# Seven half products for the gates' maps of the last six column blocks, with the final addition on GpSimd

**Trace summary.** One profiled execution on the slowest core, in us unless ns is written; L12 is line 12 of the kernel. 1 busy time (PEld: TensorE's weight loads), 2 busy tenths in 40 slices (PEclk: granted clock), 3 DMA queues, 4 the chain that ended last, 5 costly groups with the idle time before them and its releaser, 6 DMA issues.

```text
span 935.8 us, 16674 instructions; the slowest of 8 cores (934.7 to 935.8 us)
## 1 busy us (share of the span) xinstructions
PE 898.7 (96%) x5162; PEld 480.8 (51%) x5162; DVE 645.7 (69%) x901; ACT 430.2 (46%) x779; POOL 77.3 (8%) x115
## 2 busy tenths in 40 slices
PE   2899999999999999999999999999999999999996
PEld 1457868476877544444444444444444444444443
DVE  4797145588688646564557869695959796888857
ACT  4686257645577522222223362525343484434253
POOL 2121020100200111101000000000000000000000
PEclk9999999999999999999999999999999999999999
DMA  8984322220604598899849577575756666595914
GB/s 239 324 249 68 46 49 44 49 38 2 68 17 64 80 180 177 174 156 158 236 134 277 95 113 158 91 158 91 156 92 140 109 121 127 102 227 87 238 47 158
DMA packets 47941, 120.20 MB, mean 128 GB/s; under 512 B 22896, under 2 KB 22896, under 8 KB 41712
## 3 DMA queue, kind: packets, MB, share of 16 engines
q0 software_dynamic: 19328, 69.83, 45.0%
q1 hardware_dynamic: 28528, 49.29, 16.8%
HBM read 151.20 MB, written 16.78 MB: 179 GB/s over the span
## 4 chain that ended last, share of the span: by engine, by line
PE 89%; ACT 3%; issue 3%; DVE 2%; DMA 2%; DVEq 0%; SPq 0%; ACTq 0%; POOLq 0%
PE psf L533 23%; PE psf L788 20%; PE psf L841 18%; PE psf L577 8%; PE psf L581 6%; PE psf L588 3%; PE psf L798 3%; PE psf L611 1%; PE psf L659 1%; DMA arena<-w_in 1%; DMA arena<-xh 1%; PE psf L725 1%; ACT arena L912 1%; PE psf L653 1%; PE psf L673 1%
## 5 line engine op out<-in xcount | busy, mean ns | idle before, releaser
L533 PE MATMUL psf<-arena 128*128 128x512 bf16 x1024 | 221.7, 379 | 0.0
L788 PE MATMUL psf<-arena 128*128 128x512 bf16 x896 | 194.8, 379 | 0.7 <-ACT psf L1029 0.7
L841 PE MATMUL psf<-arena 128*128 128x512 bf16 x784 | 170.4, 379 | 0.0
L533 PEld LDWEIGHTS psf<-arena 128*128 128x128 bf16 x1024 | 100.0, 98 | 119.9
L788 PEld LDWEIGHTS psf<-arena 128*128 128x128 bf16 x896 | 87.5, 98 | 106.8 <-issue 1.6
L1304 DVE SCALAR_TENSOR_TENSOR arena<-psf,arena 128x512 f32<-128x512 f32 x184 | 128.5, 746 | 9.7 <-PE psf L798 5.8
L841 PEld LDWEIGHTS psf<-arena 128*128 128x128 bf16 x784 | 76.7, 98 | 92.5
L577 PE MATMUL psf<-arena 128*128 128x512 bf16 (+1 forms) x480 | 113.8, 378 | 4.3 <-DMA arena<-w_in 3.7
L1029 ACT ACTIVATE psf<-psf 128x512 f32<-128x512 f32 x60 | 33.3, 592 | 138.2 <-PE psf L788 93.8
L1270 DVE TENSOR_TENSOR arena<-psf,arena 128x512 f32<-128x512 f32 x64 | 44.0, 691 | 73.1 <-PE psf L533 73.1
L1018 ACT ACTIVATE arena<-psf 128x512 f32<-128x512 f32 x64 | 38.1, 597 | 118.4 <-PE psf L533 118.4
(11 more groups left out here) (109 smaller groups left out, 916.4 us busy)
## 6 DMA issues: line engine op xcount, KB each, us to landing
arena<-xh SPq DMA_DIRECT2D x48, 512.0 KB, 10.3
arena<-w_m POOLq DMA_DIRECT2D x24, 1024.0 KB, 10.3
arena<-w1t POOLq DMA_DIRECT2D x8, 2048.0 KB, 18.6
arena<-w_in POOLq DMA_DIRECT2D x20, 512.0 KB, 10.1
arena<-w_m POOLq DMA_DIRECT2D x16, 512.0 KB, 12.6
w1t<-arena SPq DMA_DIRECT2D x8, 1024.0 KB, 6.6
y<-arena SPq DMA_DIRECT2D x15, 512.0 KB, 3.3
arena<-w_m POOLq DMA_DIRECT2D x16, 256.0 KB, 15.0
```

The lines of the kernel that those rows point to most:

```text
L533: inst = pe.matmul(o, lhsT=l, rhs=r, start=i == 0, stop=i == len(pairs) - 1)
L788: inst = pe.matmul(o, lhsT=w1_part(wp, kc, 2 * g + x), rhs=MP[ps][mp][:, kc, :], start=opens and kc == 0, stop=kc == 3, skip_group_check=True)
L841: inst = pe.matmul(o, lhsT=HP[hp][:, f, q * 128:(q + 1) * 128], rhs=WP[wp][:, f, :], start=opens and f == 0, stop=f == 3, skip_group_check ...
```

**Starting point.**

- time, median of 3: 937.57 us
- profiled execution: time, span of the slowest core: 937.42 us, 935.8 us
- TensorE busy (matmuls): 898.7 us, 96% of the span
- VectorE busy: 645.7 us, 69%
- ScalarE busy: 430.2 us, 46%
- GpSimd busy: 77.3 us, 8%
- TensorE on the chain that ended last: 89%
- `dense` (L533) on that chain: 23%

**Task.**

```python
u = _rmsnorm(h, norm_mix_g[l])
z = jnp.einsum('bsd,dn->bsn', u, w_in[l])
q, k, v, pz, ga, gp = jnp.split(z, offs, axis=-1)      # ga, gp: 1,024 columns each
a = _attention_branch(q, k, v).astype(dt)              # 256 columns
p = _pool_branch(pz, w_pool_grp[l], pool_scale[l]).astype(dt)   # 768 columns
merged = (jax.nn.sigmoid(ga) * jnp.einsum('bsc,cd->bsd', a, w_att_out[l])
          + jax.nn.sigmoid(gp) * jnp.einsum('bsc,cd->bsd', p, w_pool_out[l]))
h = h + jnp.einsum('bsd,de->bse', merged, w_out[l])
m = _rmsnorm(h, norm_mlp_g[l])
hid = jnp.square(jax.nn.relu(jnp.einsum('bsd,df->bsf', m, w_mlp_in[l])))
h = h + jnp.einsum('bsf,fd->bsd', hid, w_mlp_out[l])
```

**Modification.** The first two column blocks (8 tiles) stay as they were. The last six become six steps, each of two column blocks (256 columns) and 1,024 tokens, in which each gate's map is cut into quarters over its 1,024 inputs, its tokens and its columns and is formed by seven half products of 4 matmuls, with sums of quarters of `uT` and of the gate weights made by VectorE ahead of them. Copies of partial results between banks are made by ScalarE (`gput_b`) and VectorE (`gput_d`). GpSimd makes the final addition of a tile (`merged_sum`) between its load requests. The W1 pieces are halved in size (16 in place of 8), and their loads and sums are spread anew; the loads of `w_out`, of h, of the MLP norm's gain and of the first W1 columns come at other places. The diff, cut to its core:

```diff
+GATE_ORDER = (("p1", "M11", "W11", "a", True), ("x", "S3", "T3", "d", True), ("v", "S2", "T2", "b", False),
+              ("p2", "M12", "W21", "a", False), ("u", "S1", "T1", "b", False), "11", ("y", "M22", "T4", "d", False),
+              "22", ("w", "S4", "W22", "b", False), "21", "12")
+MAP_BANKS = {"11": "e", "22": "a", "21": "e", "12": "a"}
+GATE_STEPS = 6
+PREP_AT = {("it", 2): (0, 1), ("it", 3): (2, 3), (0, "v"): (4, 5), (0, "21"): (6, 7), (1, "21"): (8, 9), (2, "v"): (10,),
+           (2, "12"): (11, 12), (3, "21"): (13,), (4, "v"): (14, 15)}
...
# pe_program
-            for j in range(8):
+            for j in range(2):
...
+            for n in range(GATE_STEPS):
+                jp, Tp = 1 + n // 2, n % 2
+                for item in GATE_ORDER:
+                    if isinstance(item, str):
+                        c, t = GATE_PARTS[item]
+                        j, T = 2 * jp + c, 2 * Tp + t
+                        es_, ts = slice(j * 128, (j + 1) * 128), slice(T * 512, (T + 1) * 512)
+                        dense(pe, ("gm", n, item, 0), [(wat[:, kc, es_], aT[:, kc, ts]) for kc in range(2)])
+                        dense(pe, ("gm", n, item, 1), [(Wc[:, m, es_], pooled[:, m, ts]) for m in range(6)])
+                        continue
...
+                    if name == "x":
+                        if jp == 1:
+                            pe.wait_ge(usum_done, 7 + Tp)
+                        if Tp == 0:
+                            pe.wait_ge(gsum_done, 8 * jp)
+                    for x in range(2):
...
+                        o = claim(pe, key)[:, 0:512]
+                        for kc in range(4):
+                            inst = pe.matmul(o, lhsT=WG[jp, x][wp][:, kc, :], rhs=UP[Tp][mp][:, kc, :],
+                                             start=opens and kc == 0, stop=kc == 3, skip_group_check=True)
...
-                if s % 4 == 0:
-                    pe.wait_ge(merged_done, 4 * 7 + s // 4 + 1)
+                if s % 8 == 0:
+                    pe.wait_ge(merged_done, 28 + s // 2)
# act_program
+            for n in range(GATE_STEPS):
+                for x in range(2):
+                    key = ("gput_b", n, x)
+                    full(act, ("gq", n, "p1", x))
+                    ps = claim(act, key)
+                    act.activation(out=ps[:, 0:512], in_=w512(psf[at["gq", n, "p1", x][0]]), func=AF.Copy).then_inc(ps_done[at[key][0]], 1)
+                gate_buffer_left(n, 2)
+                for x in range(2):
+                    key = ("gq", n, "x", x)
+                    act.activation(out=GS[6 + x], in_=w512(full(act, key)), func=AF.Copy).then_inc(ps_done[at[key][0]], 1)
+                sigmoids(n, "p2", "11")
+                for x in range(2):
+                    emptied(act, [("gq", n, "u", x)])
+                    act.activation(out=GS[6 + x], in_=GS[6 + x], func=AF.Sigmoid).then_inc(sig22_done, 1)
+                gate_buffer_left(n, 3)
+                sigmoids(n, "y", "21")
+                gate_buffer_left(n, 4)
+                sigmoids(n, "w", "12")
# dve_program
-            for it in range(32):
+            for it in range(8):
...
-                if it in PREP_AT:
-                    prep_sums(PREP_AT.index(it))
+                for n in PREP_AT.get(("it", it), ()):
+                    prep_sums(n)
+                if it == 2:
+                    gate_sums(1)
+                if it == 4:
+                    full(dve, ("pool", 5, 3))
+                    u_sum(0, "S1")
+                    u_sum(0, "S2")
+                elif it == 5:
+                    u_sum(0, "S4")
+                    u_sum(1, "S1")
+                elif it == 6:
+                    u_sum(1, "S2")
+                elif it == 7:
+                    u_sum(1, "S4")
+                    u_sum(0, "S3")
+                    u_sum(1, "S3")
...
+                for x in range(2):
+                    key = ("gput_d", n, x)
+                    emptied(dve, [("gq", n, "x", x)])
+                    dve.tensor_tensor(out=claim(dve, key)[:, 0:512], in0=w512(full(dve, ("gq", n, "v", x))), in1=GS[6 + x],
+                                      op=ALU.add).then_inc(ps_done[at[key][0]], 1)
+                extras("v")
+                for x in range(2):
+                    key = ("gq", n, "u", x)
+                    dve.tensor_tensor(out=GS[6 + x], in0=w512(full(dve, key)), in1=GS[6 + x], op=ALU.add).then_inc(ps_done[at[key][0]], 1)
+                for part in ("11", "22", "21", "12"):
+                    gated(n, part)
+                    extras(part)
# pool_program
+            def merged_sum(n, part):
+                c, t = GATE_PARTS[part]
+                j, T = 2 * (1 + n // 2) + c, 2 * (n % 2) + t
+                emptied(pool, [("gm", n, part, x) for x in range(2)])
...
+                pool.tensor_tensor(out=mergedT[:, j, T * 512:(T + 1) * 512], in0=GS[G_SLOT[part]], in1=GS[G_SLOT[part] + 1],
+                                   op=ALU.add).then_inc(merged_done, 1)
+
+            for n in range(GATE_STEPS):
+                for part in ("11", "22", "21", "12"):
+                    merged_sum(n, part)
+                    for piece in PREP_LOADS.get((n, part), ()):
+                        prep_load(piece)
+                    if (n, part) == (2, "11"):
+                        weights(W_ORDER.index("gp3"))
+                    if (n, part) == (4, "11"):
+                        w1b_load(0)
+                        for b in range(4):
+                            pool.wait_ge(prep_kept[b], 16 * PREP_BUF.count(b))
+                        pool.dma_start(out=wo, in_=w_out_v).then_inc(wo_in, 16)
...
-            full(pool, ("gp", 5, 3))
-            full(pool, ("ga", 5, 3))
+            pool.wait_ge(hb_done, 4)
             w1_load(0)
-            full(pool, ("po", 7, 3))
-            for i in range(2):
-                pool.wait_ge(prep_kept[i], 16 * (NPREP // 2))
             w1_sums_load(0)
# sp_program
+            full(sp, ("gq", 3, "w", 1))
+            for s in range(3):
+                load_h(s)
+            full(sp, ("gm", GATE_STEPS - 1, "12", 1))
             sp.wait_ge(merged_done, 32)
+            sp.dma_start(out=gmlp_b, in_=gmlp_d).then_inc(gmlp_in, 16)
+            for s in range(3, 7):
+                load_h(s)
             for s in range(16):
                 if s < 9:
...
+                    load_h(7 + s)
+                if s == 9:
+                    sp.dma_start(out=gfin_b, in_=gfin_d).then_inc(gfin_in, 16)
                 sp.wait_ge(hb_done, s + 1)
```

More of the change, by code:

```diff
@@ L78, with gate_banks, prep_use @@
 LAST_CHUNK = (1, NCH - 1)
-NPREP = 8
-PREP_AT = (7, 8, 12, 13, 17, 18, 22, 23)
+NPREP = 16
+def gate_banks(n):
+    return {"a": ((0, 1), (2, 3))[n % 2], "e": ((2, 3), (0, 1))[n % 2], "d": (4, 5), "b": (6, 7)}
+GATE_PARTS = {"11": (0, 0), "12": (1, 0), "21": (0, 1), "22": (1, 1)}
+GATE_ORDER = (("p1", "M11", "W11", "a", True), ("x", "S3", "T3", "d", True), ("v", "S2", "T2", "b", False),
[5 more added lines that the diff above has]
+           (2, "12"): (11, 12), (3, "21"): (13,), (4, "v"): (14, 15)}
+PREP_LOADS = {(0, "22"): (8, 9), (0, "12"): (10,), (1, "12"): (11,), (2, "11"): (12,), (2, "22"): (13,), (3, "11"): (14, 15)}
+PREP_BUF = (0, 1, 2, 3, 0, 1, 2, 3, 0, 1, 2, 0, 1, 2, 0, 1)
+def prep_use(n):
+    return PREP_BUF[:n + 1].count(PREP_BUF[n])
 class Banks:
@@ L207 @@
 W_LAST["po0"], W_LAST["po2"] = ("wc", 1, 1), ("wc", 4, 1)
-for jp in range(4):
-    W_LAST["ga%d" % jp], W_LAST["gp%d" % jp] = ("ga", 2 * jp + 1, 3), ("gp", 2 * jp + 1, 3)
+W_LAST["ga0"], W_LAST["gp0"] = ("ga", 1, 3), ("gp", 1, 3)
+for jp in range(1, 4):
+    W_LAST["ga%d" % jp], W_LAST["gp%d" % jp] = ("gq", 2 * jp - 1, "w", 0), ("gq", 2 * jp - 1, "w", 1)
 def score_tiles(gi):
@@ L300, in plan_banks @@
                 B.take((what, j, T), ALLB, "act" if what in ("ga", "gp") else "dve")
+    for n in range(GATE_STEPS):
+        bank = gate_banks(n)
+        for item in GATE_ORDER:
+            for x in range(2):
+                if isinstance(item, str):
+                    B.fill(("gm", n, item, x), bank[MAP_BANKS[item]][x], "dve")
+                    continue
+                name = item[0]
+                if name == "v":
+                    B.put(("gput_b", n, x), bank["b"][x])
+                B.fill(("gq", n, name, x), bank[item[3]][x], "dve" if name == "u" else "act", name not in ("p1", "v"))
+                if name == "v":
+                    B.put(("gput_d", n, x), bank["d"][x])
     for s in range(16):
@@ L427, in build, with quarters @@
         junk_c = V(134, 2 * KB, BF16)
-        prep = [V(176 + 14 * i, 14 * KB, BF16, "p (s n) -> p s n", s=7) for i in range(2)]
+        prep = [V(o, 7 * KB, BF16, "p (s n) -> p s n", s=7) for o in (112, 119, 168, 160)]
         PREP = {"W11": 0, "W21": 1, "W22": 2, "W12": 3, "T3": 3, "T1": 4, "T2": 5, "T4": 6}
+        GS = [V(80 + 2 * i, 2 * KB) for i in range(8)]
+        G_SLOT = {"11": 0, "21": 2, "12": 4, "22": 6}
+        def quarters(m, t0, sums):
```

(119 more changed lines are left out.)

22 lines of the change are left out of this document (17 added, 5 removed).

**Effect.** Change in run time: +1.5%.

The changed kernel takes 951.76 us (median of 4 runs, 949.68 to 954.25) against 937.60 us before: a ratio of 1.0153, 95% interval 1.0128 to 1.0177. It is slower by 14 us. The profiled execution took 954.25 us; its slowest core, core 5, spans 952.1 us.

The account below looks back on a forecast made before the run. The prediction took TensorE to set the pace where the change acts. From 937.6 us it took 10.4 us for saved matmuls and added 2.1, 1.5 and 1.5 us: 932.3 us, range 928.3 to 936.8.

Parts of the forecast that it names:

- 48 matmuls less: Six new gate steps need 56 gate matmuls each in place of 64; at 0.216 us each this saves 10.4 us.
- The stall ahead of the second product of the first new step: Before step 0's second product, TensorE waits for VectorE's token sums S4 and S3 after the eighth old tile: 2.1 us.
- The stall in the third old tile: VectorE gets 16 sums of 512 columns, 6.9 us, more than eight banks cover: some 1.5 us lost.
- The late transfers: w_out has 29 us for an 18.5 us landing; h, gain and first W1 columns cost 1.5 us at first hidden products.
- The named way to slower: Late transfers hold VectorE's adds to h and W1 sums 12 us or more; kernel takes 940 us; slower had chance 0.10.

**Why the prediction was wrong.**

The prediction was 932.3 us with a range to 936.8, faster; it measured 951.76 us, 1.53% slower. The main cause is the first two requests for W1, for its first columns and its stored sums, which the change moved into the w_out stage. There they were in flight together with SyncE's transposes of the scaled tiles. With only those two transfers cut to an eighth and a sixteenth of their bytes, the changed kernel took 939.45 us instead of 951.76 us, 12.3 us less. With only those two requests made late, the kernel before took 962 to 964 us instead of 937.5 us. The second cause is that stalls of TensorE in the old eight tiles, with a lower clock behind them, took back the 10.4 us that 48 fewer matmuls save: without the W1 collision the changed kernel was still no faster than the kernel before (ratio 1.0019).

- **48 matmuls less, 10.4 us.** Right: 336 gate matmuls at the old pace, and TensorE without a gap from 380 to 480 us. GpSimd's additions took 1.29 us each, and no wait of TensorE is put down to them.
- **The stall ahead of the second product of the first new step, 2.1 us.** Right in kind and nearly in size: 2.50 us, behind the token sums.
- **The stall in the third old tile, where VectorE gets 16 sums more, 1.5 us.** Right in kind, too small: the sums took 6.2 us in a row, and TensorE stood 2.85 + 0.42 us on the profiled core.
- **What the forecast of both stalls lacked: the clock.** It took a stall to cost its own length, 3.6 us for both. This step failed too. With the W1 transfers cut short, the granted clock of the slowest core was 0.71 from 340 to 350 us, behind gaps of 2.85 and 0.81 us and with TensorE busy 9.95 of 10 us, and 0.84 from 370 to 380 us, behind the 2.50 us gap. That is a mean between the two levels, 2.4 GHz (1.00) and 1.2 GHz. This core lost 6.2 us to stalls and some 5.2 us to the clock, the whole of the 10.4 us. Another core of the same execution had the same stalls at a clock of 1.00 and came to the hidden products in 226.0 us, where the slowest needed 230.7 us. The Trainium skill, "TensorE: Matmul & The Clock Gate", Part 1, gives a state of 2.4 GHz for a busy engine and one of 1.2 GHz for an engine that has been idle. The trace agrees: with the W1 requests put last, TensorE stood 15.2 us to 554.15 us, and the clock was 0.50 from 550 to 560 us.
- **The late transfers, 1.5 us "at the first hidden products".** This step failed most, 12.3 us in place of 1.5 us. It saw the transfers at full share already and priced their lateness as bytes to land. `w_out` did land in time, within 21.6 us, though it had some 24 us and not the 29 us forecast. What happened was that the W1 transfers held up others. With W1's 1 MB and 2 MB loads in flight from 497 us, a transpose issued at 500.49 us took 28.4 us, where the longest before took 8.6 us. VectorE scales into three `hb` tiles in turn and waits for the transpose of a tile before it writes that tile again, so it stood 21.4 us on transposes. Its adds to h then emptied no banks, and TensorE waited 2.83 and 6.19 us in the w_out stage and 6.32 us at the first hidden products, with a clock of 0.85, 0.81 and 0.71 in the windows around these waits. The other cores of that execution show it too: longest transposes of 14.9 to 21.2 us (8.7 us at most in the kernel before) and waits of 4.6 to 7.1 us at the first hidden products, while four of them also waited 3.2 to 5.1 us in the w_out stage and three not at all.
- **The named way to slower** was that late transfers hold up VectorE's adds and W1's sums for 12 us and the kernel takes 940 us. The adds were held up, by a route that the prediction did not name, through the transposes. W1's own arrival was no cause in the changed kernel: it was not what TensorE waited for. At a chance of 0.10 for slower this was priced far too low.

The loads of h and the norm's gain, moved into the same stage, were not the cause: with the W1 requests put behind the last tile and these loads unchanged, no transpose took over 7.2 us. Nor was VectorE's late start behind the gain's load: with the W1 transfers short it remained, and the wait at the first hidden products fell to 0.39 us.

The account of the slowest cores, 952.1 - 935.8 = 16.3 us: 1.0 us later at the gate stage; minus 10.4 us of matmuls; plus 5.8 us of stalls and 1.7 us of lower clock in the old tiles (windows at 0.96 and 0.87); plus 9.0 us of waits and 1.9 us of lower clock in the w_out stage; plus 7.3 us from the first hidden product on, 5.6 of them the longer wait there (6.3 in place of 0.7) and the rest put down to the clock behind it. The 1.9 us is the remainder of its stage, and an estimate like the other two sums of the clock.

**What to carry to other kernels.**

When a change moves a load, ask which small transfers will be in flight beside it and who waits for those, not only when the load itself is needed. Here two loads that arrived in time for their own readers cost 12 us through transposes out of a ring of three buffers. And price a stall of TensorE by the clock behind it too: here gaps of 2.5 to 2.9 us cost nothing more on one core and nearly their own length once more on another, and the slowest core sets the time.

**What the runs showed of the hardware.**

The same DMA engines moved less in all while the W1 loads ran beside the transposes. The views of the transfers, of the changed kernel from 500 to 530 us and of the changed kernel with the W1 requests behind the last tile from 494 to 524 us:

```profile
DMA packets 3501, 5.13 MB, mean 171 GB/s; under 512 B 2530, under 2 KB 2530, under 8 KB 3372
...
arena<-xh SPq DMA_DIRECT2D x3, 512.0 KB, 10.0
arena<-arena SPq DMA_TRANSPOSE x3, 10.3
```

```profile
DMA packets 11471, 8.77 MB, mean 292 GB/s; under 512 B 9923, under 2 KB 9923, under 8 KB 11469
...
arena<-xh SPq DMA_DIRECT2D x8, 512.0 KB, 5.7
...
arena<-arena SPq DMA_TRANSPOSE x11, 6.0
```

In 30 us, 171 GB/s and 3 transposes issued against 292 GB/s and 11. The Trainium skill, "DMA: Bandwidth & Descriptors", section "Issuing engines are not separate DMA queues", says that transfers asked for by different engines end up on the same 16 DMA engines and interleave there; the trace agrees in that SyncE's transposes were slow beside GpSimd's loads: the longest took 28.4 us with the W1 loads in flight and 7.2 us with these loads put last.

Which of the two loads does it, the one that converts from f32 or the one of stored sums, was not separated. The kernel before had its 2 MB of stored sums in flight for 12.2 us from 482.76 us beside its first transposes, and none took over 8.6 us. Nor was it found why the late requests cost the old kernel 25 to 27 us and the changed one 12 us; on the slowest core of the old kernel the longest transpose took 35.5 us and TensorE waited 20.5 us behind it, in place of 28.4 and 15.3 us.
